# Conv of a gated decoder layer regrouped: GLU output sorted by DMA, conv as 128-row matmuls between the halves of v

### Which function is being tuned?

```python
a = a_val * sigmoid(a_gate)                      # GLU, 1024 channels
a = causal_dwconv(a, conv_dw_w, conv_dw_b)       # depthwise, 31 offsets
a = silu(layer_norm(a, conv_ln_g, conv_ln_b))    # over the 1024 channels
y_a = a @ w_conv_out

u, v = split(gelu(s_in))                         # 1024 + 1024 channels
v = layer_norm(v)
v = einsum("gts,bnsgc->bntgc", ws, v) + b        # 128x128 mixing inside 128-token chunks
y_b = (u * v) @ w_sgu_out
merged = sigmoid(g_a) * y_a + sigmoid(g_b) * y_b
x = x + gate1 * (merged @ w_out)                 # then an up, conv (3), down block of 5632 channels
```

### What does the change do?

The GLU output goes first to S (128 channels a block, four token phases apart). 32 transfers a stage move it so that partition 32f + channel holds phase f of a 32-channel group. The conv then needs nine offsets of a 128x128 matrix for each group: 36 matmuls a block (288 a stage), two groups to a bank. It stands between the first and the second half of v. The sums of the layer norm follow the second chunk of v's second half. The Gelu of v follows the conv's Silu on ScalarE in program order as before. The mixing runs two blocks of u behind, where it ran one behind. The matrices hold 4,608 columns where they held 4,352; in the later stages matrices 2 and 3 are built during v's first half. Temporaries go from 5 to 6.

```diff
+            def phases(t):
+                s_ = ST[t]
+                to = abuf[:, :, :].rearrange("p (j r) q -> p r j q", r=4)
+                nq = s_.A // 4
+                for j0 in (0, 4):
+                    sp.wait_ge(*ev("glu", t, j0 + 3, 1))
+                    if s_.lead:
+                        sp.wait_ge(*ev("aready", t, j0 + 3))
+                    for f in range(4):
+                        for r in range(4):
+                            sp.dma_start(out=to[32 * f:32 * f + 32, r, j0:j0 + 4, s_.q0:s_.q0 + nq],
+                                         in_=glub[32 * r:32 * r + 32, j0:j0 + 4, f, 0:nq]).then_inc(
+                                *did(f"ph{j0 // 4}", t, by=16))
...
-                for j in range(CC):
-                    cb = [bank("cmm", t, j, r) for r in range(4)]
...
-                    for m in range(NM):
-                        for r in range(4):
-                            rows = slice(32 * r, 32 * r + 32)
-                            q = (m + 2) // 4
-                            ins = pe.matmul(cb[r][:, :Q],
-                                            lhsT=dgs[DG_AT[j]][rows, m, :, :].rearrange("p f c -> p (f c)"),
-                                            rhs=abuf[rows, j, (m + 2) % 4, q:q + Q], start=(m == 0),
-                                            stop=(m == NM - 1))
...
                 for vh in range(2):
+                    if vh == 1:
+                        for j in range(CC):
+                            pe.wait_ge(*ev("dg", t, j))
+                            if j % 4 == 0:
+                                pe.wait_ge(*ev(f"ph{j // 4}", t))
...
+                            for b in range(2):
+                                b_ = bank("cmm", t, j, b)
+                                for r in (2 * b, 2 * b + 1):
+                                    at = (r % 2) * TQ
+                                    for m in range(NM):
+                                        ins = pe.matmul(b_[:, at:at + Q],
+                                                        lhsT=dgs[DG_AT[j]][:, r, m, :, :].rearrange("p f c -> p (f c)"),
+                                                        rhs=abuf[:, 4 * j + r, m:m + Q], start=(m == 0),
+                                                        stop=(m == NM - 1))
+                                ins.then_inc(*did("cmm", t, j, b))
...
-                        if vh == 0 and n == 1:
+                        if vh == 1 and n == 1:
                             lnw = onesP[:, :, :].rearrange("p f c -> p (f c)")
...
-                    if g > 0:
+                    if g > 1:
+                        mixed(t, s_, g - 2)
+                    if g == CC - 1:
                         mixed(t, s_, g - 1)
-                    if g == CC - 1:
                         mixed(t, s_, g)
...
-        DG_AT = (0, 1, 2, 3, 0, 2, 3, 0)
-        DG_BEFORE = (None, None, None, None, 0, 2, 3, 4)
+        DG_AT = (0, 1, 2, 3, 0, 2, 0, 2)
+        DG_BEFORE = (None, None, None, None, 0, 2, 4, 5)
```

More of the change, by code:

```diff
@@ L25, in vec_layout @@
     items = [("n1g", KC), ("n2g", KC), ("fg", KC), ("b_aval", CC), ("b_agate", CC), ("b_u", CC),
-             ("b_ga", KC), ("b_gb", KC), ("cdw4", CC * (CONV_K + 3) * 4), ("cdb4", 4 * CC), ("clg4", 4 * CC), ("clb4", 4 * CC),
+             ("b_ga", KC), ("b_gb", KC), ("cdw4", 4 * CC * 36), ("cdb4", 4 * CC), ("clg4", 4 * CC), ("clb4", 4 * CC),
              ("slg", CC), ("slb", CC), ("fdw", 2 * FC * 3), ("fdb", 2 * FC), ("bada", 96),
@@ L75, in __init__ @@
         self.nslot = 12
-        self.ntmp = 5
+        self.ntmp = 6
         self.ndt = 3
@@ L151 @@
 ADA_UP = {5 + 2 * i: (40 + i,) for i in range(8)}
-FIN_ORDER = (2, 0, 1, 3)
+FIN_ORDER = (0, 1, 3, 2)
 DG_GLU0 = {1: (0,), 2: (1,), 3: (2,), 4: (3,)}
@@ L199, in plan_buffers @@
             ada(t, ADA_GLU.get(j, ()))
-        for j in range(CC):
-            for r in range(4):
-                bank.put(("cmm", t, j, r), ("ac", t, j, r))
         for vh in range(2):
+            if vh == 1:
+                for j in range(CC):
+                    for b in range(2):
+                        bank.put(("cmm", t, j, b), ("ac", t, j, 2 * b + 1))
             for n in range(cfg.st[t].chunks):
                 bank.put(("vmm", t, vh, n), ("vadd", t, vh, n))
-                if vh == 0 and n == 1:
+                if vh == 1 and n == 1:
                     bank.put(("lnm", t), ("mean", t))
@@ L213, in plan_buffers @@
                 tmp.put(("gu", t, g, s), ("ub", t, g, s))
-            for i in (g - 1, g)[:1 if g < CC - 1 else 2]:
+            for i in (g - 2, g - 1, g)[:1 if g < CC - 1 else 3]:
                 for s in range(2):
@@ L311, in _build @@
         acb = X[:, CC * TM:].rearrange("p (g q) -> p g q", q=TQ)
-        vall = X[:, 0:6 * 1024].rearrange("p (n c) -> p n c", c=1024)
+        vall = X[:, 0:6 * 1024].rearrange("p (h n c) -> p n h c", h=2, c=512)
         XA = X[:, 0:CC * TM].bitcast(BF16)
         ub = XA[:, 0:CC * TM].rearrange("p (c t) -> p c t", t=TM)
-        NM = CONV_K + 3
-        DGE = NM * 128
+        NM = 9
+        DGE = 4 * NM * 128
         G = sb("G", [128, HK * TM // 2], F32)
@@ L322, in _build @@
         AWW = CC * AQ * 2
-        abuf = G[:, 0:AWW].bitcast(BF16).rearrange("p (c f q) -> p c f q", f=4, q=AQ)
+        abuf = G[:, 0:AWW].bitcast(BF16).rearrange("p (g q) -> p g q", q=AQ)
         a2 = G[:, 0:CC * TM // 2].bitcast(BF16).rearrange("p (c f q) -> p c f q", f=4, q=TQ)
@@ L346, in sqk @@
             return 2 + k % 14
-        DG_AT = (0, 1, 2, 3, 0, 2, 3, 0)
-        DG_BEFORE = (None, None, None, None, 0, 2, 3, 4)
-        dgs = [d.rearrange("p (m f c) -> p m f c", f=4, c=32)
-               for d in (G[:, AWW:AWW + DGE // 2].bitcast(BF16), S_[:, KC * TM - DGE:], XA[:, 0:DGE], XA[:, DGE:2 * DGE])]
+        glub = S_[:, 0:CC * TM].rearrange("p (c f q) -> p c f q", f=4, q=TQ)
+        DG_AT = (0, 1, 2, 3, 0, 2, 0, 2)
+        DG_BEFORE = (None, None, None, None, 0, 2, 4, 5)
+        XE = X[:, :].bitcast(BF16)
+        dgs = [d.rearrange("p (r m f c) -> p r m f c", r=4, f=4, c=32)
+               for d in (G[:, AWW:AWW + DGE // 2].bitcast(BF16), S_[:, KC * TM - DGE:], XA[:, CC * TM:CC * TM + DGE],
+                         XE[:, 2 * KC * TM - DGE:])]
         slots = [sb(f"slot{i}", [128, SLOT_E], BF16) for i in range(cfg.nslot)]
@@ L367, in _build @@
         hcar = sb("hcar", [128, KC, 2], BF16)
-        acar = sb("acar", [128, CC, 4, 8], BF16)
+        acar = sb("acar", [128, 4 * CC, 8], BF16)
         bnst = sb("bnst", [128, 6, 12], F32)
@@ L507, in _ @@
                             *did(f"yout{q}", t - 1, by=16))
+                phases(t)
                 channels(t)
@@ L628, in _ @@
                 Q = s_.Q
-                for j in range(CC):
-                    cb = [bank("cmm", t, j, r) for r in range(4)]
-                    pe.wait_ge(*ev("dg", t, j))
-                    pe.wait_ge(*ev("glu", t, j, 1))
-                    pe.wait_ge(*(ev("aready", t, j) if s_.lead else ev("ahalo", t)))
-                    for m in range(NM):
-                        for r in range(4):
-                            rows = slice(32 * r, 32 * r + 32)
-                            q = (m + 2) // 4
-                            ins = pe.matmul(cb[r][:, :Q],
-                                            lhsT=dgs[DG_AT[j]][rows, m, :, :].rearrange("p f c -> p (f c)"),
-                                            rhs=abuf[rows, j, (m + 2) % 4, q:q + Q], start=(m == 0),
-                                            stop=(m == NM - 1))
-                    ins.then_inc(*did("cmm", t, j))
-                for vh in range(2):
+                for vh in range(2):
+                    if vh == 1:
+                        for j in range(CC):
+                            pe.wait_ge(*ev("dg", t, j))
+                            if j % 4 == 0:
+                                pe.wait_ge(*ev(f"ph{j // 4}", t))
+                            if j == 0 and not s_.lead:
+                                pe.wait_ge(*ev("ahalo", t))
+                            for b in range(2):
+                                b_ = bank("cmm", t, j, b)
[7 more added lines that the diff above has]
+                                ins.then_inc(*did("cmm", t, j, b))
                     wv = [slot()[:, :].rearrange("p (k c) -> p k c", c=256) for _ in range(4)]
@@ L805, in _ @@
                 for j in range(CC):
-                    act.wait_ge(*ev("cmm", t, j))
                     if t > 0 and j % 4 == 0:
@@ L809, in _ @@
                     for r in range(4):
-                        act.activation(out=acb[:, 4 * j + r, 0:Q], in_=bk("cmm", t, j, r)[:, :Q],
+                        if r % 2 == 0:
+                            act.wait_ge(*ev("cmm", t, j, r // 2))
+                        at = (r % 2) * TQ
+                        act.activation(out=acb[:, 4 * j + r, 0:Q], in_=bk("cmm", t, j, r // 2)[:, at:at + Q],
```

(95 more changed lines are left out.)

### What did one profiled run look like?

The page is one execution under the profiler, slowest core; times in us unless marked ns, Lnnn a source line. Parts: engine busy times, 40 slices in busy tenths (PEclk is TensorE's granted clock), DMA queues, the critical chain, the costliest instruction groups (busy, mean ns, idle before and its releaser), DMA issues.

```text
span 3640.8 us, 70378 instructions; the slowest of 8 cores (3626.1 to 3640.8 us)
## 1 busy us (share of the span) xinstructions
PE 3388.5 (93%) x27492; PEld 2317.3 (64%) x27492; DVE 1619.0 (44%) x2724; ACT 979.8 (27%) x1795; POOL 447.0 (12%) x846
## 2 busy tenths in 40 slices
PE   0589799998999999999999999999989999999996
PEld 0367477666777766755555565556677776777774
DVE  0444122465256555522256624554662226633644
ACT  1223111343023322411143402332141114311321
POOL 1101011111111110100101111111101111111110
PEclk9799899999999999999999999999999999999998
DMA  9978999799786883866637667558949775768763
GB/s 209 173 117 147 189 156 159 131 166 186 130 144 115 156 171 82 177 104 104 120 71 143 118 99 126 99 86 149 207 78 179 122 131 100 126 100 141 123 102 100
DMA packets 171924, 485.87 MB, mean 133 GB/s; under 512 B 30544, under 2 KB 50128, under 8 KB 171600
## 3 DMA queue, kind: packets, MB, share of 16 engines
q0 software_dynamic: 121248, 409.04, 67.5%
q1 hardware_dynamic: 50352, 72.33, 7.1%
HBM read 868.78 MB, written 17.30 MB: 243 GB/s over the span
## 4 chain that ended last, share of the span: by engine, by line
PE 84%; DMA 10%; DVE 2%; issue 2%; ACT 2%; another core or an unknown queue 0%; POOL 0%; DVEq 0%; ACTq 0%; POOLq 0%; SPq 0%
PE bank L733 31%; PE bank L558 30%; PE bank L750 16%; PE bank L711 5%; DMA slot<-w_ada 4%; DMA slot<-w_up 3%; PE bank L638 2%; DMA xs<-xT 1%; DMA slot<-w_cs 1%; DMA slot<-w_in 1%; ACT h L772 1%; DVE rstd L923 0%; DVE X L970 0%; DVE G L1115 0%
## 5 line engine op out<-in xcount | busy, mean ns | idle before, releaser
L733 PE MATMUL bank<-h,slot 128*128 128x322 bf16 (+1 forms) x8448 | 1246.0, 310 | 23.9 <-DMA slot<-w_up 13.8
L733 PEld LDWEIGHTS bank<-h,slot 128*128 128x128 bf16 x8448 | 822.8, 97 | 443.6 <-issue 30.1
L558 PE MATMUL bank<-h,slot 128*128 128x320 bf16 (+6 forms) x5376 | 818.1, 311 | 34.5 <-DMA slot<-w_in 17.7
L558 PEld LDWEIGHTS bank<-h,slot 128*128 128x128 bf16 x5376 | 524.1, 98 | 303.9 <-issue 42.9
L750 PE MATMUL bank<-G,slot 128*128 128x320 bf16 (+1 forms) x4224 | 614.0, 308 | 6.4 <-DVE X L1237 6.4
L877 ACT ACTIVATE tmp<-bank,vecs_s 128x320 f32<-128x320 f32 (+1 forms) x528 | 332.8, 634 | 1015.0 <-PE bank L733 1014.9
L750 PEld LDWEIGHTS bank<-G,slot 128*128 128x128 bf16 x4224 | 413.7, 98 | 205.8 <-issue 7.0
L1198 DVE SCALAR_TENSOR_TENSOR tmp<-bank,vecs_s,tmp 128x320 f32<-128x320 f32 (+1 forms) x528 | 302.2, 572 | 363.7 <-ACT tmp L877 362.3
L1201 DVE SCALAR_TENSOR_TENSOR tmp<-bank,vecs_s,tmp 128x320 f32<-128x320 f32 (+1 forms) x528 | 302.6, 573 | 56.7 <-DVE tmp L1198 2.3
L1237 DVE SCALAR_TENSOR_TENSOR X<-bank,dv,X 128x320 f32<-128x320 f32 (+1 forms) x192 | 109.3, 572 | 391.4 <-PE bank L750 391.3
L417 POOL DMA_DIRECT2D slot<-w_up x264 | 139.9, 531 | 1048.9 <-PE bank L733 781.8
(11 more groups left out here) (105 smaller groups left out, 2029.7 us busy)
## 6 DMA issues: line engine op xcount, KB each, us to landing
slot<-w_up POOLq DMA_DIRECT2D x264, 512.0 KB, 6.9
slot<-w_in POOLq DMA_DIRECT2D x168, 512.0 KB, 9.7
slot<-w_dn POOLq DMA_DIRECT2D x192, 352.0 KB, 5.7
slot<-w_ada POOLq DMA_DIRECT2D x96, 512.0 KB, 30.1
slot<-w_cs POOLq DMA_DIRECT2D x48, 512.0 KB, 10.5
slot<-w_out POOLq DMA_DIRECT2D x48, 512.0 KB, 7.3
xs<-xT SPq DMA_DIRECT2D x72, 192.0 KB, 12.8
slot<-w_v POOLq DMA_DIRECT2D x24, 512.0 KB, 12.7
```

What stands on the lines that cost most here:

```text
L558: ins = pe.matmul(psap, lhsT=l, rhs=r, start=(i == 0), stop=(i == n - 1))
L733: ins = pe.matmul(b_[:, :n], lhsT=wu[jf][half][:, k, :], rhs=h[:, k, lo:lo + n], start=(k == 0), stop=(k == KC - 1))
```

### How fast was the old version?

| what | before |
|---|---|
| times of three runs | 3644.71, 4175.62, 4064.08 us (median 4064.08) |
| profiled execution | 3642.41 us, span 3640.8 us on the slowest core, cores 3626.1 to 3640.8 |
| granted clock, mean of the core | 0.976 |
| TensorE busy | 3388.5 us, 93% |
| VectorE, ScalarE, GpSimd busy | 1619.0, 979.8, 447.0 us |
| chain that ended last | TensorE 84%, DMA 10%, VectorE 2%, ScalarE 2% |
| stretch of the conv on TensorE, three stages | 225.3 to 264.2, 1405.0 to 1440.0, 2632.3 to 2668.8 us |
| conv matmul, first stage, 32x161 | median 230 ns, four row groups side by side |
| first stage, TensorE's wait for w_cs at 383 to 396 us | 12.96 us |
| 32 matmuls of 128x324 right after that wait, and the next 32 of that shape | 7.28 us, 4.56 us |

### What was predicted before the run?

The prediction took TensorE's order of work as the bound. Its terms summed to -10, +9 and +4 us by stage, 3 us longer, yet it stated 3638 us, range 3600 to 3668, with 0.92 for within 2%.

### Did it help?

New time over old: 1.0051, so slower.

The changed kernel is slower: its ratio to the kernel before is 1.0051, 95% interval 1.0037 to 1.0065, or some 19 us of 3645.

The account below looks back on a forecast made before the run.

Parts of the forecast that it names:

- The wait for v: At the first mixing, TensorE waits for normalized v: 11 us in the second stage, 10 in the third, 7 in the first.
- The slow matmuls after a wait: On TensorE after each wait, a slower clock costs some 2.5 us.
- the wait before the merge: At the end of u, the three mixings there cost 1.5 us.
- The saving in the conv: In the conv, 26 to 29 us a stage, 82 us in all against 110: a saving of 28 us.
- the transfers of the GLU output should hide behind v's first half: Between GLU and the conv, the new transfers should be covered by v's first half, at no stated cost.
- this way to a slower result: GLU output transfers land late behind earlier stores; TensorE waits 40 us each stage, 3,760 us; slower by over 2% 0.03.
- the first stage, "-10 us": First stage 10 us shorter, with later waits for weights absorbing its 7 us wait for v.
- The sum: Over the three stages: first -10 us, second +9, third +4, together 3 us longer.

### Why was the prediction wrong?

**The main cause.** The change moves the sums and the layer norm of the conv from v's first half to its second, ahead of v's own Gelu and normalization. That order, put alone into the kernel before, made it 0.80% slower (1.0055 to 1.0105): 29 us, with 31.1 us of TensorE waiting for the normalized v, where the kernel before waited 2.0. Letting TensorE do more of u first, in the changed kernel, brought it level with the kernel before (0.9998, 0.9965 to 1.0031). The second cost is that of the new transfers of the GLU output: without them the changed kernel came to 1.0012 (0.9965 to 1.0058). With both edits it took 0.9940 (0.9907 to 0.9973) of the time before, so the regrouped conv is a gain once these two costs are gone; that kernel leaves out a sorting which the conv needs, so it is a bound and no way out.

**The wait for v was right within 2.2 us a stage.** The prediction put it at 11, 10 and 7 us in the second, third and first stage; measured 10.6, 12.2 and 8.3. For the second stage it summed the chain of sums, Silu, Gelu, v's statistics and normalization (46 us) against TensorE's 35 us of other work. Both came out: 45.5 and 35.0. The slow matmuls after a wait were forecast at 2.5 us and cost 1.9 us in the second stage (7.22 less 5.37); the wait before the merge was forecast at 1.5 us and was 1.9 to 2.1.

**The saving in the conv was right in size for two stages and wrong in reason.** Forecast were 26 to 29 us a stage; measured 26.3, 28.7 and 36.4, and 26.5 in the third once the transfers were left out. But the prediction said that in the second stage 32-row matmuls hold TensorE for 35 us where whole ones need 24.5. That read the length of the stretch as work. In fact four row groups side by side went through 136 matmuls of 192 columns in 3.00 us, while 36 whole ones took 3.15. TensorE was busy on the conv for 77.0 us in the three stages before and 73.1 after. Of the 35 us of before a good part was standing, as its timeline shows:

```profile
1425.29 2.98 PE L638 MATMUL bank<-G,X 32*128 32x192 bf16 x133 [1.49 <-DVE X L944]
1428.88 0.26 PE L638 MATMUL bank<-G,X 32*128 32x192 bf16 x3 [0.61 <-issue]
1430.36 2.75 PE L638 MATMUL bank<-G,X 32*128 32x192 bf16 x122 [1.23 <-ACT X L810]
```

In the second half of the stretch a block came every 5.1 us, the time of one matrix (4.68 us) and one copy (0.55 us, overlapping a little) on VectorE; and inside the blocks TensorE stood in gaps that end with no other engine's work ("issue"), 29.7 us in the three stages, none in the list of waits after. The trace says more of them. Its DMA queue 8, which it calls "instruction", moved eight or nine packets of 16 KB beside the 1,088 matmuls of a stretch, and two or three beside 288 (totals of 225 to 265 us before and of 259 to 286 us after: queue, packets, MB, share):

```profile
q8 instruction: 9, 0.15, 1.6%
```

```profile
q8 instruction: 3, 0.05, 0.7%
```

All 110 of these gaps over 0.8 us, on the eight cores of the profile before, end 2.2 to 2.9 us after such a packet starts. So by their timing they look like waits for instructions; no run changed the number of instructions alone. The change takes two of six matrices, 9.3 us of VectorE, out of this stretch in the later stages, and the gaps went with the 32-row matmuls. How the saving divides between the matrices and the gaps was not tried. The Trainium skill, page "TensorEngine Tiling (Array Packing)", section "Theoretical Speedup", says that with 32 rows in use packing gives up to 4 times. The trace agrees: 136 matmuls of 192 columns one after another at 85 ns would take 11.6 us, by an estimate, and four row groups took 3.00. So whole-row matmuls had little left to win in TensorE's own time.

**The step that failed: "the transfers of the GLU output should hide behind v's first half".** In the third stage they did not: v's first half is 17.6 us there, and the issue of the transfers ran to 2670.7, 30 us past GLU's end at 2640.8. The reason stands on SyncE's queue, where four stores of the stage before (1,536 KB each) are issued ahead of them (time from issue to landing, shortest, median and longest, of the four stores and of the 32 transfers):

```profile
DMA to landing us min/median/max: 20.8/38.5/48.4
```

```profile
DMA to landing us min/median/max: 1.9/8.3/44.0
```

The last store landed at 2653.4, and the first transfer, issued at 2608.4, landed at 2652.4. In the second stage the last store had landed at 1379.6, 24 us before GLU's end, the first transfer landed at 1380.2, and nothing was late. On all eight cores and in both stages the first of these transfers landed within 4.4 us of the last store. TensorE waited 1.0 and 6.7 us in the third stage, and 36 matmuls then took 4.96 us instead of 2.67. Leaving these transfers out made that stage 10.6 us shorter (medians of the eight cores) and moved the kernel from 1.0051 to 1.0012 by the centres, 14 us. The prediction had this way to a slower result, small packets behind the stores of the stage before, but as 40 us in every stage.

**The second step that failed: the first stage, "-10 us".** It came out at -0.7 us in the middle of the eight cores, from GLU's end to the output product (+1.6 us on core 5, where the waits named here were read). The prediction let later waits for weights absorb the wait for v. In fact TensorE first stood 7.0 us for v's weights right after GLU (3.5 to 4.5 us on three other cores), which the prediction put at nothing; and the conv's output was ready later too, its 32 transfers back to channels fell among the stream of weights, and their issue took 75.2 us where it had taken 35.1; TensorE waited 19.8 us for them. With the order alone changed in the kernel before, the same wait was 21.1 us, so it belongs to the order and not to the new transfers. It is not all loss: without these transfers the stage was 7.6 us shorter in the middle of four cores (3.7 to 13.3 us on single ones), and waits of 7.0 and 4.7 us for the weights of the merge came back.

**The sum.** Forecast were -10, +9 and +4 us, 3 us longer; measured -0.7, +8.5 and +13.4, 21 us in the profiled executions and 19 us in the timed ones. So the second stage came out as worked out, and the two steps above hold the rest, some 9 us each. The stated time, 3638 us, is a third fault: it forecast a faster kernel, and did not follow from that sum, as 3 us on top of the 3645 of before is 3648.

### What carries over to other kernels?

Before a stretch is charged to an engine, divide it: busy time of its instructions, gaps, and which engine sets the period. When a piece of work is moved in front of another on a shared engine, follow the other's chain to its consumer, with the work that the consumer has left to do meanwhile as the measure; here a few blocks more of independent work were worth 0.5%. Small transfers that are timed by data fall where the data is late, and there they queue behind what their own queue still moves and beside whatever streams: look at when the transfers ahead of them land and at the DMA share of that stretch, not at that of the kernel.

### What did the runs show of the hardware?

- Small transfers took over twice as long to issue beside the weights. The last sixteen of the GLU output (48 and 42 KB) needed 12.6 us in the second stage and 28.4 us in the first, where all queues together moved 136 GB/s against 75 (SyncE's queue after, and the DMA totals of 1400 to 1425 and of 225 to 262 us):

```profile
1404.93 12.55 SPq L499 DMA_DIRECT2D G<-S  x16
...
DMA packets 2601, 1.88 MB, mean 75 GB/s; under 512 B 2339, under 2 KB 2339, under 8 KB 2598
```

```profile
227.96 28.44 SPq L499 DMA_DIRECT2D G<-S  x16
...
DMA packets 4354, 5.03 MB, mean 136 GB/s; under 512 B 3374, under 2 KB 3374, under 8 KB 4351
```

  The Trainium skill, page "DMA: Bandwidth & Descriptors", section "Queues, rings and completion order", says that each DMA engine takes turns between its queues, a packet at a time. The longer issue beside the weights fits this, but no run here separates the turns from the bandwidth.
- Small transfers issued behind large stores on the same queue landed only about when the last store did: in the third stage 44.0 us after their issue for the first of them, where the shortest later took 1.9 us.
- A stream of 32-row matmuls in four row groups had gaps inside its blocks, up to 3.5 us, in the kernel before (29.7 us) and again with only the order changed (26.6 us). The list of waits of the conv in 288 whole matmuls a stage has none. All 110 gaps over 0.8 us on the eight cores before end 2.2 to 2.9 us after a 16 KB packet of the queue "instruction" starts. The timing speaks for waits for instructions; no edit tried it.
- After TensorE stood for 10.59 us, the 32 matmuls that follow took 7.22 us against 5.37, at a granted clock of 0.50 (1.2 GHz) from 1506 to 1509 us and 1.00 (2.4 GHz) from 1514 us on; after standing for 2.47 us, in the run with the mixing later, 7.04 us. The largest such extra read here, 7.38 us against 4.56 in the first stage of the kernel before, followed a wait of 3.59 us. Over these the length of the wait hardly mattered to this cost, so several short waits cost more than one long one.
